# Four reordered places around an expert loop, and the loop's down weights requested from ScalarE's queue

### What is the reference?

```python
xn = rms_norm(h, norm_mix)
proj = xn @ w_in                                  # qkv, z, a/b, attention q k v, f, merge gates
y_a = (rms_norm(gated_delta_rule(...)) * silu(z)) @ w_branch_gdn
y_f = forgetting_attention(q_f, k_f, v_f, log_f) @ w_branch_fox
h = h + (sigmoid(m_a) * y_a + sigmoid(m_f) * y_f) @ w_out

hn = rms_norm(h, norm_ffn)
scores = sigmoid(hn @ w_router)                   # 64 experts
idx = top_k(scores + router_bias, 8)
gates = normalised scores of the 8 chosen * 2.5
routed = sum over experts of (silu(hn @ we_gate) * (hn @ we_up) * gate) @ we_down
shared = (silu(hn @ ws_gate) * (hn @ ws_up)) @ ws_down
h = h + routed + shared
h = h + sigmoid(rms_norm(h, ple_gate_norm) @ w_ple_gate) * rms_norm(p @ w_ple, ple_norm)
```

### Which lines change?

1. The small projection (`small`) is formed after the first quarter of the second tile, and VectorE takes it up one tile earlier.
2. In the attention loop the product that stood after the transposes of group 6 stands ahead of them, that of group 7 between groups 6 and 7, and the first half of the first `yf` product is done inside group 7.
3. The normed `hn` is written in two halves, each with its own count, and the transposes wait by halves.
4. The router's second step stands after two of eight chunks of the shared gate product. The first of the three `hparts` is made right after each token block's transposes; the other two for the first token block are made ahead of the router's result, those of the second in one piece where both were made before. `parts_ready` is counted once for each token block.
5. In the expert loop, SyncE requests only gate and up weights; ScalarE requests the down weights, at the end of its work for each pair. ScalarE's loop is written as nine turns of three pairs, five single pairs, and a further loop for later passes.

```diff
@@ SyncE
-            sp.wait_ge(parts_ready, 2 * NT)
+            sp.wait_ge(parts_ready, NT)
             load_down(0, slice(0, 2))
             sp.wait_ge(shared_done, 1)
             load_down(2, slice(4, 6))
             with sp.Fori(0, PAIRS // SLOTS - 1) as k:
                 for s in range(SLOTS):
-                    load_pair(s, bass.ds(k * 6 + (6 + 2 * s), 2), k * SLOTS + (s + 1))
+                    sp.wait_ge(pgu_filled, k * SLOTS + (s + 1))
+                    load_gate_up(s, bass.ds(k * 6 + (6 + 2 * s), 2))
             for i in range(PAIRS // SLOTS * SLOTS, PAIRS):
-                load_pair(i % SLOTS, slice(2 * i, 2 * i + 2), i - SLOTS + 1)
+                sp.wait_ge(pgu_filled, i - SLOTS + 1)
+                load_gate_up(i % SLOTS, slice(2 * i, 2 * i + 2))
@@ ScalarE
+            def first_part(n):
+                act.wait_ge(xn_ready, NT + 2 * n + 2)
+                a.activation(hparts[:, 0, n, :], hn[:, n, :], ACT.Copy).then_inc(first_parts, 1)
             normed_columns(0)
             embedding(0, 1)
+            first_part(0)
             embedding(1, 0)
             normed_columns(1)
             embedding(1, 1)
+            first_part(1)
             drain("routerT", routerT, cols_used=S)
             drain("router", sg[:, :, :], ACT.Sigmoid, cols_used=P)
-
-            for n in range(NT):
-                act.wait_ge(xn_ready, NT + n + 1)
-                a.activation(hparts[:, 0, n, :], hn[:, n, :], ACT.Copy).then_inc(parts_ready, 1)
...
+            def load_down(s, pick, done):
+                act.wait_ge(y_filled[1], done)
+                act.dma_start(d_in[s], we_down[0, pick].rearrange("e (q c) d -> q e (c d)", c=2)).then_inc(d_loaded[s], 16)
+
+            with act.Fori(0, PAIRS // SLOTS - 1) as k:
+                for s in range(SLOTS):
+                    pair(k * SLOTS + (s + 1))
+                    load_down(s, bass.ds(k * 6 + (6 + 2 * s), 2), k * SLOTS + (s + 1))
+            for i in range(PAIRS - PAIRS % SLOTS - SLOTS, PAIRS):
+                pair(i + 1)
+                if i + SLOTS < PAIRS:
+                    load_down(i % SLOTS, slice(2 * (i + SLOTS), 2 * (i + SLOTS) + 2), i + 1)
@@ TensorE
+                    if (c2, i) == (1, 0):
+                        small_columns()
...
             for g in range(8):
-                if g < 6:
+                if g < 7:
                     fillers(g)
                 for f in (2 * g, 2 * g + 1):
                     pe.wait_ge(sdiv, f + 1)
                     transposes(f"pT.{f}", [scores[f % 4][:, k * P:k * P + P] for k in range(3)])
                 if g < 6:
                     products(g + 2)
+                elif g == 6:
+                    fillers(7)
                 else:
-                    fillers(g)
+                    for q in range(4):
+                        wait_drained(pe, f"pv.{q}")
+                    first_chunks()
...
             def normed_columns(n):
-                pe.wait_ge(xn_ready, NT + n + 1)
                 for j in range(2):
+                    pe.wait_ge(xn_ready, NT + 2 * n + j + 1)
                     transposes(f"hT.{n}.{j}", [hn[:, n, P * c:P * c + P] for c in range(4 * j, 4 * j + 4)])
...
-            shared(0, sgw, 0)
+            shared(0, sgw, 0, range(0, 2))
             wait_drained(pe, "routerT")
...
             close(ins, "router")
+            shared(0, sgw, 0, range(2, KC))
             close(shared(0, suw, DE), "sh.0")
@@ VectorE
             embedding(1, 0)
+            def rest_of_parts(n):
+                dve.wait_ge(first_parts, n + 1)
+                dve.wait_ge(xn_ready, 3 * NT)
+                for j in range(2):
+                    wait_filled(dve, f"hT.{n}.{j}")
+                seq(v.tensor_tensor(hn[:, n, :], hn[:, n, :], hparts[:, 0, n, :], ALU.subtract))
+                seq(v.tensor_copy(hparts[:, 1, n, :], hn[:, n, :]))
+                v.tensor_tensor(hparts[:, 2, n, :], hn[:, n, :], hparts[:, 1, n, :], ALU.subtract).then_inc(parts_ready, 1)
+            rest_of_parts(0)
             embedding(1, 1)
...
-            for n in range(NT):
-                dve.wait_ge(parts_ready, n + 1)
-                for j in range(2):
-                    wait_filled(dve, f"hT.{n}.{j}")
-                seq(v.tensor_tensor(hn[:, n, :], hn[:, n, :], hparts[:, 0, n, :], ALU.subtract))
...
             place_tokens(slice(0, 2))
-            for n in range(NT):
-                seq(v.tensor_copy(hparts[:, 1, n, :], hn[:, n, :]))
-                v.tensor_tensor(hparts[:, 2, n, :], hn[:, n, :], hparts[:, 1, n, :], ALU.subtract).then_inc(parts_ready, 1)
+            rest_of_parts(1)
             shared_hidden(1)
```

More of the change, by code:

```diff
@@ L324, in program @@
         hidT_filled, hidT_ready, shared_done = sem("hidT_filled"), sem("hidT_ready"), sem("shared_done")
-        parts_ready, gparts_ready = sem("parts_ready"), sem("gparts_ready")
+        first_parts, parts_ready, gparts_ready = sem("first_parts"), sem("parts_ready"), sem("gparts_ready")
         passes_ready = sem("passes_ready")
@@ L861, in _, with pair @@
             np_act = act.value_load(passes[0:1, 1:2], min_val=PAIRS // 2, max_val=PAIRS // 2 * (P // CAP))
[L862 to L871, removed]
+            def pair(t):
+                act.wait_ge(pgu_filled, t)
+                a.activation(sil, bank[4][:, 0:DE], ACT.Silu).then_inc(psilu, 1)
+                act.wait_ge(phidT_filled, t)
+                a.activation(hidT, bank[7][:, 0:DE].rearrange("p (c t) -> p c t", c=2), ACT.Copy).then_inc(phidT_ready, 1)
+                gathered(t + 1)
+                act.wait_ge(y_filled[0], t)
+                a.activation(y[:, 0:WT], bank[4][:, :], ACT.Copy).then_inc(y_ready[0], 1)
+            def load_down(s, pick, done):
[9 more added lines that the diff above has]
+                    load_down(i % SLOTS, slice(2 * (i + SLOTS), 2 * (i + SLOTS) + 2), i + 1)
+            with act.If(np_act > PAIRS // 2):
+                with act.Fori(PAIRS // 2, np_act) as k:
+                    for s in range(2):
+                        pair(k * 2 + (s + 1))
             squares(2, h, hn, (6, 8))
@@ L916, in weights, with half_product @@
                 return wring[k % A_SLOTS]
-            def half_product(o, lhs, rhs, fresh):
-                for c in range(HC):
+            def half_product(o, lhs, rhs, fresh, chunks=range(HC)):
+                for c in chunks:
                     ins = t.matmul(o[:, :], lhs[:, c, :], rhs[:, c, :], start=fresh and c == 0, stop=c == HC - 1, skip_group_check=not fresh)
@@ L1007, in beside, with small_columns @@
                     key_products(name)
+            def small_columns():
+                wait_drained(pe, "smallT")
+                pe.wait_ge(folds_made, 1)
+                o = open_bank("small")
+                for n in range(NT):
+                    ins = t.matmul(o[:, 32 * n:32 * n + 32], narrowT[:, n * P:n * P + P], fold32[:, :], start=True, stop=True)
+                close(ins, "small")
             for c2 in range(12):
@@ L1034, in _ @@
                     close(ins, "smallT")
[L1035 to L1038, removed]
-                    for n in range(NT):
-                        ins = t.matmul(o[:, 32 * n:32 * n + 32], narrowT[:, n * P:n * P + P], fold32[:, :], start=True, stop=True)
-                    close(ins, "small")
                 if c2 == 2:
@@ L1189, in fillers, with first_chunks @@
                     product(p, k)
+            def first_chunks():
+                a00, _, _, _ = token_blocks(LEFT[YF_])
+                weights(W_PAIRED + 2 * YF_)
+                half_product(open_bank("yf.A"), a00, halves_of(YF_)[0], True, (0, 1))
             products(0)
@@ L1213, in _ @@
                 close(ins, name)
-            for g in range(4):
-                wait_drained(pe, f"pv.{g}")
-            product(YF_, 1)
+            a00, _, _, _ = token_blocks(LEFT[YF_])
+            half_product(ps("yf.A"), a00, halves_of(YF_)[0], True, (2, 3)).then_inc(half_filled, 1)
             for g in range(4, 8):
@@ L1270, in _, with shared @@
             pe.wait_ge(shared_loaded, 32)
-            def shared(n, w, lo):
+            def shared(n, w, lo, chunks=range(KC)):
                 o = ps(f"sh.{n}")
-                for c in range(KC):
+                for c in chunks:
                     ins = t.matmul(o[:, lo:lo + DE], actT[:, c, n * P:n * P + P], w[:, c, :], start=(c == 0), stop=(c == KC - 1))
@@ L1336, in add_to_tokens @@
                 ins.then_inc(added, 1)
-            pe.wait_ge(parts_ready, 2 * NT)
+            pe.wait_ge(parts_ready, NT)
             wait_drained(pe, "rank")
@@ L1494, in _ @@
                                 k = step(ins)
-                if c2 == 1:
+                if c2 == 0:
                     dve.wait_ge(bias_loaded, 48)
@@ L1503, in _ @@
                     v.tensor_tensor(t_s, t_s, u_s, ALU.max).then_inc(logs_ready, 1)
+                if c2 == 1:
                     dve.wait_ge(soft, 3)
@@ L1893, in normed @@
```

(8 more changed lines are left out.)

### Where does the old version spend its time?

One profiled execution on the slowest core, in us unless ns is written; L12 is line 12 of the kernel. 1 busy time (PEld: TensorE's weight loads), 2 busy tenths in 40 slices (PEclk: granted clock), 3 DMA queues, 4 the chain that ended last, 5 costly groups with the idle time before them and its releaser, 6 DMA issues.

```text
span 930.0 us, 16630 instructions
## 1 busy us (share of the span) xinstructions
PE 910.9 (98%) x7076; PEld 453.0 (49%) x7076; DVE 382.8 (41%) x808; ACT 195.0 (21%) x392; POOL 45.2 (5%) x72
## 2 busy tenths in 40 slices
PE   8999999999999999998999999999999999999998
PEld 6788755445745554455434334344344343343344
DVE  3456735954677876946111111111121121111147
ACT  2213200021427550131111111111111111111122
POOL 4011100050100000010000000000000000000000
PEclk9999999999999999999999999999999999999999
DMA  8452425563152239673999999999999999999941
GB/s 268 161 181 93 179 91 158 166 196 120 62 180 75 108 118 387 263 284 155 394 420 420 421 421 422 422 423 421 421 422 422 422 423 421 422 421 422 419 169 45
DMA packets 66028, 266.00 MB, mean 286 GB/s; under 512 B 11290, under 2 KB 13963, under 8 KB 41035
## 3 DMA queue, kind: packets, MB, share of 16 engines
q1 hardware_dynamic: 65978, 265.54, 72.4%
q10 hardware_dynamic: 16, 0.00, 0.0%
HBM read 263.69 MB, written 1.84 MB: 286 GB/s over the span
## 4 chain that ended last, share of the span: by engine, by line
PE 90%; DMA 4%; DVE 2%; ACT 2%; issue 1%; POOL 0%; SPq 0%; DVEq 0%; POOLq 0%; ACTq 0%
PE bank L1354 22%; PE bank L921 15%; PE bank L1372 11%; PE bank L911 9%; PE bank L1022 9%; PE bank L1334 6%; PE bank L1322 5%; DMA arena<-in_we_up 4%; PE bank L1403 2%; PE bank L898 2%; PE bank L984 2%; PE bank L1274 2%; PE bank L1361 1%; PE bank L1122 1%; PE bank L1286 1%
## 5 line engine op out<-in xcount | busy, mean ns | idle before, releaser
L1354 PE MATMUL bank<-arena 128*32 128x512 f32 x2048 | 225.7, 592 | 1.0 <-DMA arena<-in_we_up 1.0
L1354 PEld LDWEIGHTS bank<-arena 128*32 128x32 f32 x2048 | 66.7, 110 | 153.9 <-issue 152.0
L921 PE MATMUL bank<-arena 128*128 128x512 f32 x264 | 117.6, 597 | 0.0
L1372 PE MATMUL bank<-arena 128*32 128x512 f32 x1024 | 116.5, 595 | 0.0
L2000 DVE SCALAR_TENSOR_TENSOR arena<-arena,gslot,bank 128x256 f32<-128x256 f32 x32 | 15.4, 480 | 212.3 <-ACT arena L866 212.3
L1022 PE MATMUL bank<-actT,arena 128*128 128x256 f32 x384 | 88.2, 389 | 0.0
L911 PE MATMUL bank<-arena,actT 128*128 128x512 f32 x192 | 83.5, 593 | 0.0
L1022 PEld LDWEIGHTS bank<-actT,arena 128*128 128x128 f32 x384 | 74.1, 196 | 11.0 <-issue 0.8
L921 PEld LDWEIGHTS bank<-arena 128*128 128x128 f32 x264 | 48.9, 190 | 58.0 <-issue 57.9
L667 ACT ACTIVATE arena<-bank 128x512 f32<-128x512 f32 (+2 forms) x69 | 35.5, 534 | 157.0 <-PE bank L911 82.7
L866 ACT ACTIVATE arena<-bank 128x256 f32<-128x256 f32 x32 | 12.3, 384 | 259.7 <-PE bank L1354 259.7
(11 more groups left out here) (302 smaller groups left out, 811.7 us busy)
## 6 DMA issues: line engine op xcount, KB each, us to landing
arena<-in_we_gate SPq DMA_DIRECT2D x32, 2048.0 KB, 20.3
arena<-in_we_up SPq DMA_DIRECT2D x32, 2048.0 KB, 24.8
arena<-in_we_down SPq DMA_DIRECT2D x32, 2048.0 KB, 23.1
arena<-in_w_in SPq DMA_DIRECT2D x17, 2048.0 KB, 8.2
arena<-in_w_branch_gdn SPq DMA_DIRECT2D x2, 2048.0 KB, 8.0
arena<-in_w_branch_fox SPq DMA_DIRECT2D x2, 2048.0 KB, 8.3
arena<-in_w_out SPq DMA_DIRECT2D x2, 2048.0 KB, 9.1
arena<-in_w_ple_gate SPq DMA_DIRECT2D x2, 2048.0 KB, 32.4
```

What stands on the lines that cost most here:

```text
L921: ins = t.matmul(o[:, :], lhs[:, c, :], rhs[:, c, :], start=fresh and c == 0, stop=c == HC - 1, skip_group_check=not fresh)
L1354: ins = t.matmul(bank[4][i * CAP:i * CAP + CAP, :], xg[:, c, i * CAP:i * CAP + CAP], w, start=(c == 0), stop=(c == KC - 1))
L1372: ins = t.matmul(bank[4 + j][i * CAP:i * CAP + CAP, :], hidT[:, c, i * CAP:i * CAP + CAP], d_in[s][:, i % 2, c * D + WT * j:c * D + WT * j ...
```

### How long did it take before?

| what | value |
|---|---|
| time, median of 3 runs | 930.91 us (929.65 to 931.52) |
| the profiled execution: its own time, its span | 931.98 us, 930.0 us |
| TensorE busy over the span | 910.9 us, 98% |
| VectorE, ScalarE busy | 382.8 us, 195.0 us |
| first gate and up products of the expert loop start | 440.09 us |
| gate and up products of two pairs in the middle start | 695.59 us and 709.78 us |
| DMA, 700 to 800 us | 422 GB/s, busy share 1.01 |
| one transfer of gate, up or down weights | 2048 KB |
| from request to landing, the first of the two `w_ple_gate` and the second | 31.4 to 33.5 us |

### What was predicted before the run?

TensorE was taken to bound the kernel ahead of the expert loop, TensorE and DMA almost level inside it. 6.8 us gained less 5.0 us lost, some 2 us off, taken as 2.5 us, gave 928.5 us, range 923.5 to 931.5 us.

### What happened to the run time?

About level: a run takes 0.19% less time than it did.

| | before | after |
|---|---|---|
| time, median of 20 runs each | 931.14 us | 929.51 us |
| range | 927.06 to 933.09 us | 928.23 to 930.63 us |
| ratio | | 0.9981 (95%: 0.9974 to 0.9989) |
| profiled execution: its own time, its span | 931.98, 930.0 us | 930.16, 928.4 us |

The kernel became faster by 0.19%, beyond the noise. The two traces show that this is the difference of two large terms.

What follows compares the result with a forecast made beforehand.

Steps and rivals of the forecast that it cites:

- The two streams of the loop: Expert loop: TensorE 14.19 us a pair, DMA 14.9 us; three-pair lead hides this until the last pair; DMA start moves with TensorE.
- Overtaking: End of expert loop: the last down transfer in ScalarE's queue overtakes what waits in SyncE's; last up weights land 5.0 us later.
- how many transfers overtake, and whom: End of expert loop: one down transfer, 2.1 MB at 422 GB/s, passes the last pair's up weights, costing 5.0 us.
- My hedge: Expert loop: the overtaking need not be whole, so 2.5 us off was taken where the sum gave some 2 us.
- The gain ahead of the loop: Ahead of the expert loop: reordering removes TensorE waits of together 6.8 us, and nothing of this is lost in itself.
- the attention order: Ahead of the attention transposes: the reordering removes a TensorE wait of 2.0 us.
- the halves of the norm together with the router and the parts: Ahead of the loop: waits removed, 2.8 us for the shared expert's hidden block and 0.5 us for the second normed block.
- The early part: Ahead of the loop: the reordering removes TensorE's wait for the logarithms, 1.5 us.
- The strongest way to the other side: Expert loop: two queues lower DMA rate 1% over 430 us, 4.3 us; with overtaking about 933 us; slower by over 0.2%: 0.10.

### Why was the prediction right in its sum and wrong in its terms?

**The main cause of the outcome.** The change has two parts that nearly cancel. The reordering alone makes the kernel 11.0 us faster (920.0 us; before 930.96 us). The down weights on ScalarE's queue alone make it 9.1 us slower (939.83 us; before 930.73 us). Together they measured 929.51 us against 931.14 us, ratio 0.9981 (0.9974 to 0.9989). I had forecast 928.5 us, as 6.8 us gained ahead of the loop and somewhat less than 5.0 us given back in it. That the outcome was so near is luck: both terms were too small, by more than 4 us each, and the two errors cancelled.

**The two streams of the loop.** I said that in the loop TensorE and DMA are almost level (14.19 us of work and 14.9 us of transfers for a pair), that the lead of three pairs is used up at the last pair, and that the start of the DMA stream moves with TensorE. This held: with the down weights back on SyncE's queue the loop starts at 429.91 us in place of 440.09, has no wait for weights, and the whole gain reaches the end. It even grows there by 1.3 us, as the loop's own waits for up weights (1.0 us before) are gone as well.

**Overtaking.** I said that a second queue lets a down transfer requested later go ahead of up weights that still wait in SyncE's queue, with no change of the DMA rate. This was right and is shown. The rate is 422 GB/s with one queue and with two. With only the last two of 29 down transfers on ScalarE's queue the kernel takes 931.1 us; with these same two requested only after the up weights have landed, 924.0 us, and the up weights of the second-to-last pair then take 33.20 us to land in place of 43.10 us. With the first 18 on ScalarE's queue it takes 921.3 us: nearly all of these overtake weights that are still ahead of their use, and the last cost waits of 1.1 us. The Trainium skill, in "DMA: Bandwidth & Descriptors", section "Queues, rings and completion order", says that each DMA engine takes turns between the queues it has work for, packet by packet; the traces agree: while a down transfer's 256 packets move, they are 52% of the bytes (median of the 29), and it lands 14.1 us after its request while up weights take 32.1 us. The same page, in "Issuing engines are not separate DMA queues", says that transfers of different engines run on the same 16 DMA engines; the unchanged 422 GB/s agrees.

**The step that failed: how many transfers overtake, and whom.** I looked at the last pair's up weights alone, and counted the one down transfer requested behind them: 5.0 us. But the pair before has no slack either: its weights are needed 14.2 us earlier and come 14.9 us earlier. Its up weights wait long enough in SyncE's queue (37.10 us) for two down transfers to pass. Two transfers are 9.94 us, and they delay the second-to-last pair from 855.65 us (reordering alone) to 865.43 us, 9.8 us. This builds up over thirteen pairs: all up weights of the loop come two transfers later, so the lead runs out at 686 us already, and from there TensorE goes at the pace of the DMA, 14.9 us a pair. The last pair then waits for nothing. I should have asked for every pair near the end how many transfers can pass it, and taken the largest loss after the lead. My hedge, that the overtaking need not be whole, was wrong in direction.

**The gain ahead of the loop: right places, one mis-sized term.** Read from the two traces, the attention order gave 2.2 us (2.0 forecast), and the halves of the norm together with the router and the parts gave 3.2 us (3.3 forecast): 0.3 us the halves, behind which a wait of 0.4 us is left of 0.5, and 3.0 us the rest. The early part gave 4.5 us where I had taken only its wait, 1.5 us. Behind this wait the trace of before has a tile at 8.68 us in place of 7.00 us with a granted clock of 0.84, and I did not look at how long the work behind a wait takes. This 1.7 us is not a fixed price: two other kernels with the same wait show 7.00 us and 1.00 in their profiles. Another 0.5 us is an earlier start in that execution, 0.5 us a gap ahead of the small inverse products that vanished, and 0.3 us the eight products of the small projection, which took 0.80 us for 1.07. With the small projection put back at its old place, on top of the reordering alone, the kernel took 923.62 us, 3.6 us more; its trace shows 1.8 us of them, the wait of 1.5 us and the slower products of 0.3 us, and the rest stays open.

**The strongest way to the other side**, as I had put it, was a DMA rate lower by 1% with two queues. It did not come; the stretches in the middle of the loop show 422 GB/s in both kernels.

### What carries over to other kernels?

In this loop, with DMA at 422 GB/s and 30 us of requests waiting in its queue, a second queue did not raise the rate; it only changed who lands first. Transfers from the short queue passed those of the long one, and it cost as much as the passed ones lacked in lead: 1.3 us for 18 transfers passed early in this loop, 11.1 us for two at its end. So where DMA is as full, keep weights that are used in a fixed order in one queue, and when you count the price, do it for each late consumer, not for the last one alone. And try parts of a change one by one: here 920.0 us lay within a change that measured 929.5 us.

### What was not expected of the hardware?

- The length of one wait of TensorE matters beyond its sum, and not in every execution. Behind waits of 3.39 and 4.10 us the granted clock of the stretch fell to 0.83, so part of it ran at 1.2 GHz and not at 2.4, and 64 products took 8.46 and 8.76 us in place of about 7.0. Behind waits of at most 0.8 us it stayed at 1.00, with 7.12 us at most. In between both were seen. Behind a wait of 1.5 us it was 0.84 in one profile and 1.00 in two others. Behind the wait of 2.7 to 2.8 us ahead of the shared expert's hidden block it was 1.00 in the kernel before (16 products in 3.46 us) and 0.83 with the second queue alone (5.14 us). So a wait of TensorE that a change removes can have cost more than its length, in some executions and not in others. The Trainium skill, in "TensorE: Matmul & The Clock Gate", section "HAM oscillation — how this bites in real kernels", says that waits for DMA can throttle TensorE again; the rows behind the waits of 3.39 and 4.10 us agree.
- The sharing between the two queues was even, although the time to landing does not look like it. Of the 422 GB/s a down transfer has 149 GB/s over its 14.1 us. But in the changed kernel's trace its first packet starts only 3.5 us after the request (3.5 to 3.6 us in all 29). Then its 256 packets, of 8192 bytes each, start within 9.5 us (median), with 52% of the bytes moved in that time; half of the rate would be 9.9 us for it.
